# Attention mask added by TensorE in the score banks instead of by VectorE, in a two-layer encoder trunk

## What was changed

The mask, rounded to fp32r, is multiplied by an identity into each score bank, and the score products add to it. VectorE's masking pass goes; one VectorE operation takes the maxima of both banks from PSUM, unscaled, and the scale moves to the maxima and into the exponential, which reads PSUM. The score banks therefore come free only after the exponentials. Of the transposes, the second bank of each odd pair is copied by VectorE instead of ScalarE. ScalarE makes the rounded mask and identity once, ahead of the loop.

```diff
+            act.wait_ge(consts_in, 16)
+            nc.scalar.activation(mask_r[:, :], consts[:, C_MASK:C_MASK + BANK], ACT.Copy).then_inc(mask_ready, 1)
+            nc.scalar.activation(ident_r[:, :], ident, ACT.Copy).then_inc(mask_ready, 1)
...
                     act.wait_ge(maxed, s + 1)
-                    if s >= 3:
-                        act.wait_ge(probs_ready, s - 2)
                     for i in range(4):
-                        nc.scalar.activation(probs[:, k, i, :], probs[:, k, i, :], ACT.Exp,
-                                             bias=neg_max[:, k, i:i + 1], accum_out=row_sum[:, k, i:i + 1])
+                        nc.scalar.activation(probs[:, k, i, :], score_rows(s, i // 2, i % 2), ACT.Exp,
+                                             bias=neg_max[:, k, i:i + 1], scale=HD ** -0.5,
+                                             accum_out=row_sum[:, k, i:i + 1])
...
-                    nc.scalar.activation(pT[:, j % 2, :, :, :].rearrange("p b k t -> p b (k t)"), psum[:, 4:6, :],
-                                         ACT.Copy).then_inc(pT_act, 1)
+                    n = 2 - j % 2
+                    nc.scalar.activation(pT[:, j % 2, 0:n, :, :].rearrange("p b k t -> p b (k t)"),
+                                         psum[:, 4:4 + n, :], ACT.Copy).then_inc(pT_act, 1)
...
-                    if s >= 3:
-                        dve.wait_ge(pT_psum, s - 2)
-                    for b in range(2):
-                        nc.vector.scalar_tensor_tensor(
-                            probs[:, k, 2 * b:2 * b + 2, :].rearrange("p q t -> p (q t)"), bank(2 * (s % 2) + b),
-                            HD ** -0.5, mask[:, 0, :], ALU.mult, ALU.add).then_inc(masked, 1)
-                    for b in range(2):
-                        dve.wait_ge(masked, 2 * s + b + 1)
-                        last = nc.vector.reduce_max(row_max[:, k, 2 * b:2 * b + 2], probs[:, k, 2 * b:2 * b + 2, :], AX.X)
+                    last = nc.vector.reduce_max(row_max[:, k, :].rearrange("p (b q) -> p b q", b=2),
+                                                psum[:, 2 * (s % 2):2 * (s % 2) + 2, :].rearrange(
+                                                    "p b (q t) -> p b q t", t=T), AX.X)
...
+                if s >= 2 and s % 2 and s < PAIRS + 2:
+                    j = s - 2
+                    dve.wait_ge(pT_psum, j + 1)
+                    nc.vector.tensor_copy(pT[:, 1, 1, :, :].rearrange("p k t -> p (k t)"),
+                                          bank(5)).then_inc(pT_dve, 1)
...
                     if s >= 2:
-                        pe.wait_ge(masked, 2 * (s - 1))
+                        pe.wait_ge(exped, s - 1)
+                    for b in range(2):
+                        nc.tensor.matmul(bank(2 * (s % 2) + b), ident_r[:, :], mask_r[:, :], start=True,
+                                         stop=False, skip_group_check=True)
...
-                                                    start=True, stop=True)
+                                                    start=False, stop=True, skip_group_check=True)
...
                     pe.wait_ge(probs_ready, j + 1)
                     if j:
                         pe.wait_ge(pT_act, j)
+                        pe.wait_ge(pT_dve, j // 2)
...
                     pe.wait_ge(pT_act, j + 1)
+                    pe.wait_ge(pT_dve, (j + 1) // 2)
```

More of the change, by code:

```diff
@@ L122, in build @@
         inv_denom = sb("inv_denom", [P, 3, 4], where=attn)
+        mask_r = sb("mask_r", [P, BANK], f32r, where=attn)
+        ident_r = sb("ident_r", [P, P], f32r, where=attn)
         attn.close()
@@ L200, in build @@
         qkT_psum, qkT_act, qkT_dve = sem("qkT_psum"), sem("qkT_act"), sem("qkT_dve")
-        scores, masked, maxed, exped = sem("scores"), sem("masked"), sem("maxed"), sem("exped")
+        mask_ready = sem("mask_ready")
+        scores, maxed, exped = sem("scores"), sem("maxed"), sem("exped")
         probs_ready = sem("probs_ready")
-        pT_psum, pT_act = sem("pT_psum"), sem("pT_act")
+        pT_psum, pT_act, pT_dve = sem("pT_psum"), sem("pT_act"), sem("pT_dve")
         o_psum, o_hi, o_lo = sem("o_psum"), sem("o_hi"), sem("o_lo")
@@ L291, in bank, with score_rows @@
             return psum[:, i, a:b]
+        def score_rows(s, b, qb):
+            return bank(2 * (s % 2) + b, qb * T, qb * T + T)
         def heads_view(ap):
@@ L756, in _ @@
             step(nc.vector.tensor_scalar(neg_sink[:, :], sink[:, :], -1.0, None, ALU.mult))
-            mask = consts[:, C_MASK:C_MASK + 512].unsqueeze(1).broadcast_to([P, 2, 512])
             for s in range(PAIRS + 3):
@@ L776, in _ @@
                     sinks = lambda t: t[:, first:first + 5:4].unsqueeze(2).broadcast_to([P, 2, 2])
-                    step(nc.vector.scalar_tensor_tensor(by_head(neg_max), by_head(row_max), -1.0, sinks(neg_sink),
+                    step(nc.vector.scalar_tensor_tensor(by_head(neg_max), by_head(row_max), -HD ** -0.5, sinks(neg_sink),
                                                         ALU.mult, ALU.min))
@@ L1189, in _ @@
             pe.wait_ge(qkT_dve, 2)
+            pe.wait_ge(mask_ready, 2)
             for s in range(PAIRS + 3):
@@ L1199, in _ @@
                             rows = slice(HD * b, HD * b + HD)
-                            last = nc.tensor.matmul(bank(2 * (s % 2) + b, qb * T, qb * T + T),
+                            last = nc.tensor.matmul(score_rows(s, b, qb),
                                                     qkT[rows, s, qb * P:qb * P + P], qkT[rows, PAIRS + s // 4, :],
-                                                    start=True, stop=True)
+                                                    start=False, stop=True, skip_group_check=True)
                     last.then_inc(scores, 1)
@@ L1228, in _ @@
             pe.wait_ge(o_lo, PAIRS)
-            pe.wait_ge(masked, 2 * PAIRS)
+            pe.wait_ge(exped, PAIRS)
             x_tiles = [lambda kk, tt, i=i: x_cols(2 * i + kk, tt) for i in range(4)]
@@ L1489, in shape_constants @@
         far = np.abs(keys[None, :] - (qb * P + r)[:, None]) > 128
-        c[:, C_MASK + qb * T:C_MASK + qb * T + T] = np.where(far, np.float32(-1e30), np.float32(0))
+        c[:, C_MASK + qb * T:C_MASK + qb * T + T] = np.where(far, np.float32(-2.0 ** 100), np.float32(0))
     inv_freq = np.float32(10000.0) ** (-np.arange(0, HD, 2, dtype=np.float32) / np.float32(HD))
```

## The program it belongs to

```python
q, k, v = split(x @ w_qkv)                      # 16 query heads, 4 key/value heads, 64 wide
q, k = rope(q), rope(k)
s = einsum('bnqkgd,bnjkd->bnkgqj', q, k) * 64 ** -0.5
s = where(abs(kpos - qpos) <= 128, s, -1e30)    # window
m = maximum(max(s, -1), sink)
p = exp(s - m)
p = p / (sum(p, -1) + exp(sink - m))
o = einsum('bnkgqj,bnjkd->bnqkgd', p, v) @ w_o
x = layer_norm(alpha * x + o)
```

## Where the time went without the edit

| | |
|---|---|
| median of 3 runs | 1682.22 us (1681.4 to 1683.9) |
| profiled execution: time / span | 1683.21 / 1681.4 us |
| busy share of the span: TensorE, VectorE, ScalarE | 94%, 70%, 55% |
| first score product to first product of the output projection | 60.54 to 103.21 us |
| busy in the stretch 85 to 95 us: TensorE, VectorE, ScalarE | 6.42, 9.66, 7.65 of 10 us |
| 16 mask operations, 128x512 | 10.2 us, mean 680 ns |
| 16 row-maximum operations, 128x512 | 10.1 us, mean 673 ns |
| one product with a 512-column panel on the chain of waits | 0.23 us |
| granted clock, 60 to 75 us / 75 to 85 us | 0.61 / 0.99 |

### Profiler output for the unedited kernel

One profiled execution on the slowest core, in us unless ns is written; L12 is line 12 of the kernel. 1 busy time (PEld: TensorE's weight loads), 2 busy tenths in 40 slices (PEclk: granted clock), 3 DMA queues, 4 the chain that ended last, 5 costly groups with the idle time before them and its releaser, 6 DMA issues.

```text
span 1681.4 us, 20048 instructions
## 1 busy us (share of the span) xinstructions
PE 1576.1 (94%) x7485; PEld 1275.8 (76%) x7486; DVE 1179.2 (70%) x905; ACT 920.8 (55%) x703; POOL 137.5 (8%) x104
## 2 busy tenths in 40 slices
PE   6788999998878999999997999999999999999993
PEld 5567888878657888888886888888887887887882
DVE  3675454557764888444443888888888888888886
ACT  3544433333232776334333777777777777777772
POOL 0103000004402001000000001001001001001000
PEclk9899999998995999999998999999999999999996
DMA  9336555543533999555554999999999999999991
GB/s 294 99 126 193 187 188 193 182 151 133 165 113 104 347 364 344 192 188 176 185 180 160 331 364 353 380 364 348 380 369 347 375 362 357 378 360 360 372 348 76
DMA packets 190528, 440.86 MB, mean 262 GB/s; under 512 B 11796, under 2 KB 15053, under 8 KB 190480
## 3 DMA queue, kind: packets, MB, share of 16 engines
q1 hardware_dynamic: 182272, 428.79, 72.2%
q0 software_dynamic: 6928, 10.24, 1.8%
q10 hardware_dynamic: 1280, 1.16, 0.3%
HBM read 439.76 MB, written 10.49 MB: 268 GB/s over the span
## 4 chain that ended last, share of the span: by engine, by line
PE 88%; DVE 6%; ACT 1%; issue 1%; POOL 1%; DMA 1%; ACTq 0%; SPq 0%; DVEq 0%; POOLq 0%
PE psum L1091 28%; PE psum L1093 27%; PE psum L1092 27%; PE psum L1260 2%; DVE w_lo L721 2%; POOL tap_mats L447 1%; ACT w_hi L516 1%; PE psum L1454 1%; DMA raw<-in_attn_w_qkv_dram 1%; PE psum L1394 1%; PE psum L1332 1%; DVE probs L767 1%; DVE row_max L772 1%; DVE stats L817 1%; DVE X L831 0%
## 5 line engine op out<-in xcount | busy, mean ns | idle before, releaser
L721 DVE TENSOR_TENSOR w_lo<-raw,w_hi 128x2048 fp32r<-128x2048 f32 x402 | 929.6, 2318 | 330.3 <-ACT w_hi L516 326.1
L516 ACT ACTIVATE w_hi<-raw 128x2048 fp32r<-128x2048 f32 x402 | 768.7, 1915 | 369.9 <-PE psum L1093 338.0
L1091 PE MATMUL psum<-w_hi,xg_hi 128*128 128x512 f32 x1008 | 405.7, 402 | 9.1 <-issue 8.7
L1093 PE MATMUL psum<-w_hi,xg_lo 128*128 128x512 f32 x1008 | 400.7, 398 | 0.0
L1092 PE MATMUL psum<-w_lo,xg_hi 128*128 128x512 f32 x1008 | 398.5, 395 | 0.0
L1091 PE MATMUL psum<-w_hi,hT_hi 128*128 128x512 f32 x616 | 244.8, 397 | 4.8 <-DVE hT_lo L859 4.8
L1093 PE MATMUL psum<-w_hi,hT_lo 128*128 128x512 f32 x616 | 244.2, 396 | 0.0
L1092 PE MATMUL psum<-w_lo,hT_hi 128*128 128x512 f32 x616 | 243.9, 396 | 0.0
L1091 PEld LDWEIGHTS psum<-w_hi,xg_hi 128*128 128x128 f32 x1008 | 190.4, 189 | 57.5 <-issue 10.9
L1093 PEld LDWEIGHTS psum<-w_hi,xg_lo 128*128 128x128 f32 x1008 | 190.1, 189 | 46.4
L1092 PEld LDWEIGHTS psum<-w_lo,xg_hi 128*128 128x128 f32 x1008 | 190.6, 189 | 44.3
(11 more groups left out here) (172 smaller groups left out, 1021.8 us busy)
## 6 DMA issues: line engine op xcount, KB each, us to landing
raw<-in_moe_w_gate_dram SPq DMA_DIRECT2D x114, 1024.0 KB, 6.2
raw<-in_moe_w_up_dram SPq DMA_DIRECT2D x112, 1024.0 KB, 6.1
raw<-in_moe_w_down_dram SPq DMA_DIRECT2D x112, 1024.0 KB, 6.0
raw<-in_ffn_w_gate_dram SPq DMA_DIRECT2D x14, 1024.0 KB, 5.1
raw<-in_ffn_w_up_dram SPq DMA_DIRECT2D x14, 1024.0 KB, 5.0
raw<-in_ffn_w_down_dram SPq DMA_DIRECT2D x14, 1024.0 KB, 4.9
raw<-in_conv_pw_w_dram SPq DMA_DIRECT2D x12, 1024.0 KB, 5.0
raw<-in_attn_w_qkv_dram SPq DMA_DIRECT2D x6, 1024.0 KB, 16.0
```

Of the source, the lines that this page charges most:

```text
L516: nc.scalar.activation(w_hi[:, n0 % SPLIT, :], raw[:, n0 % RAW, :], ACT.Copy).then_inc(hi_ready, 1)
L721: nc.vector.tensor_tensor(w_lo[:, n0 % SPLIT, :], raw[:, n0 % RAW, :], w_hi[:, n0 % SPLIT, :].bitcast(fp32), ALU.subtract).then_inc(lo_rea ...
L1091: nc.tensor.matmul(o, st[0], mv[0], start=start, stop=False)
L1093: return nc.tensor.matmul(o, st[1], mv[0], start=False, stop=stop)
```

## Measured

The edit hardly moved the run time (-0.18%).

The changed kernel takes 1680.62 us, the kernel before 1683.35 us, both as medians of 20 runs: a ratio of 0.9982, with a 95% interval of 0.9975 to 0.999, so 2.7 us less. The same program measured again, against further runs of the kernel before, came to 1680.37 against 1682.99 us, ratio 0.9984 (0.9975 to 0.9993).

The account below looks back on a forecast made before the run. VectorE was taken to bound the attention loop before, with three engines nearly even after; 3.5 to 4 us saved in the last five steps, about 1.1 us lost at the tail, net about 2.6: 1679.6 us, range 1676.8 to 1682.6.

Parts of the forecast that it names:

- VectorE bounds the loop before: Attention loop before the change: VectorE sets the pace, 4.56 us a step, busy 9.66 of 10 us.
- a step takes 3.8 us: Attention loop after the change: 3.8 us a step, with VectorE about 3.7, TensorE about 3.65 and ScalarE near 3.5.
- VectorE's step: Attention loop: without the 1.20 us mask pass, with 0.35 us of copy on average, VectorE needs about 3.7 us.
- TensorE's mis-sized term: Attention loop: TensorE's own work of about 3.2 us gains two mask products of 0.23, about 3.65 us a step.
- 3.5 to 4 us over the last five steps: Attention loop: steps of 3.8 us in roughly the last five steps save 3.5 to 4 us.
- the start brings no gain: First pairs of the loop: low clock, added mask products and the third pair's wait, so no gain is counted.
- The loss that was foreseen: Start of the loop: scores of the third pair now wait for the first exponentials; no separate size given.
- the tail costs 1.1 us: Last division to projection: about 1.1 us more than the 5.43 us before.
- this queue: Loop's end: division 1.15, small residue 0.35, panel split 2.28 and VectorE's copy 0.69 us come ahead of the last product.
- what follows did move with the loop: After the attention loop: what follows is bound by TensorE and should move with the net gain of about 2.6 us.

## Review

### Why the prediction came out right, and where its terms were off

**The main cause.** The mask pass, 1.20 us a step on VectorE, set the pace of the attention loop. With the mask added by TensorE in the score banks, the last four steps from one pair's row maxima to the next fell from 4.57 to 3.88 us each (18.27 to 15.52 us in sum), and the first three from 11.25 to 8.58 us together, or to 9.76 in an execution with a low clock there. The tail gives back up to 2.0 us. Measured: 1680.62 against 1683.35 us, ratio 0.9982 (0.9975 to 0.999), at a forecast of 1679.6 us, 2.6 us less than the 1682.2 us known then.

**That VectorE bounds the loop before: right.** From the first mask pass to the eighth row maxima the chain of waits of the kernel before holds VectorE alone. Two of its executions took 11.24 and 11.25 us for the first three steps and 18.27 us each for the last four; the third step took 4.23 us at a granted TensorE clock of 0.69 and 4.24 at 0.87. Over the whole span TensorE is busy 94%, but in this stage it is VectorE that counts. The Trainium skill (Perfetto Trace Analysis, Optimization Strategy) says that the most-contended engine can change over a kernel's regimes; the trace agrees: TensorE was busy 9.95 of 15 us in the loop before, VectorE 14.58.

**That a step takes 3.8 us: right in size, but not by the engine that was put first.** The prediction gave VectorE 3.7 us a step and TensorE 3.65, with two mask products of 0.23 us each, and took 3.8 because the engines lay so close. The busy times of TensorE, its weight loads, VectorE, ScalarE and GpSimd over 15 us, in the middle of the loop before (its second execution) and after:

```profile
76.00:91.00 15.00, 9.95 (x76) 6.57 (x77) 14.58 (x45) 12.04 (x39) 0.00 (x0) 1.00 0.00 0
```

```profile
72.00:87.00 15.00, 14.89 (x106) 9.23 (x103) 13.74 (x40) 12.21 (x45) 0.00 (x0) 1.00 0.00 0
```

TensorE has next to no idle time left: its mask products take 0.33 us each on the chain of waits, 0.66 a step, and its own work comes to 3.77 us, which is the pace. With the mask products left out, steps of 3.32 and 3.92 us took turns, 3.62 on average, with VectorE operations one behind the other on the chain of waits; so VectorE's step was sized well. That TensorE's mis-sized term ended at the 3.8 us forecast is in part luck. The gain was put at 3.5 to 4 us over the last five steps, and that came true: from the third to the eighth row maxima it went from 22.50 us to 18.51, and to 18.96 in the execution with the low clock.

**That the start brings no gain: this step failed.** The prediction counted nothing for the first pairs, because the clock was low there, the mask products come on top and the third pair's scores wait for the first exponentials. But VectorE set the pace there as well. The two steps from the first to the third row maxima took 7.01 us before, and after the change 5.59 at full clock and 6.19 in an execution with a low clock from 66.9 to about 70.6 us: 0.8 to 1.4 us less. Ahead of the first maxima, with the transposes at full clock, it was 0.6 us less. The loss that was foreseen is there, TensorE waiting for the first exponentials before the third pair's scores, but it is 2.12 us once, and the shorter VectorE steps of the first pairs outweigh it.

**That the tail costs 1.1 us: right in kind, too small.** From the eighth row maxima to the projection it went from 8.23 to 10.25 us (in a second execution of the kernel before, at a granted clock of 0.82 there, it was 9.53). The timeline of the changed kernel there (start us, length us, idle before in brackets):

```profile
92.09 0.42 DVE L800 TENSOR_TENSOR xT_lo<-psum,xT_hi 128x256 fp32r<-128x256 f32 x1 [0.45 <-ACT xT_hi L571]
92.43 2.28 DVE L730 TENSOR_TENSOR w_lo<-raw,w_hi 128x2048 fp32r<-128x2048 f32 x1
...
94.62 0.68 DVE L795 COPY pT<-psum 128x512 f32<-128x512 f32 x1
...
95.41 1.08 PE L1237 MATMUL psum<-pT,v 128*64 128x256 f32 x8 [1.56 <-issue]
```

ScalarE's half of the last transposes was copied by 93.47 us, but VectorE's half stands behind the panel split of 2.28 us, so the last product starts at 95.41. The prediction named this queue, but left out the 0.45 us for which VectorE waits ahead of its residue. With all copies back on ScalarE, it took 5.43 us instead of 6.94 from the last division to the projection, and the kernel 1678.85 us instead of 1680.37: the copy is 1.5 of the 2.0 us. The rest comes ahead of the last division, which starts 3.31 us after the eighth row maxima instead of 2.80, as ScalarE starts the last exponentials 0.85 us behind these maxima instead of 0.19.

**The sum.** The last five steps brought the 3.5 to 4 us that were counted, the first pairs 0.8 to 1.4 us that weren't, with 0.6 more ahead of them at equal clock, and the tail cost 0.9 us more than counted. These errors partly cancel; that the total came so near 2.6 us with terms that were off is in part luck.

**What stays open.** From the transposes to the projection the profiles show 46.1 to 46.6 us before and 40.8 to 43.2 after, 2.9 to 5.8 us less, while the medians lie 2.7 us apart (1.7 to 4.2 by the interval). Both profiles of the changed kernel are of executions faster than its median. From the projection to the end of the span they took 1577.9 us, the two of the kernel before 1578.2 and 1579.4: there what follows did move with the loop, as was forecast. Idle products in TensorE's waits kept its clock up through the changed loop, but in the kernel before only at the start of it, and didn't clearly widen the distance: 1682.8 against 1679.8 us. In the profile of the changed kernel with idle products this stage took 40.80 us, but 275.5 instead of 272.7 us went by between the projection and the convolution, with a fall of the clock at 357 us that the other profiles don't show. The convolution then waited for a transfer, and from the projection to the end it was 1583.6 us. Whether an earlier end of the loop makes such losses more frequent, or they are chance, these few profiles don't tell.

### What to carry to other kernels

Before work is taken off the engine that paces a loop, add up the step of each other engine: the loop goes no lower than the next one, here 3.8 us of TensorE behind 4.57 us of VectorE. Size what the new work costs on the engine that takes it over: here a mask product took 0.33 us where 0.23 had been read from another product. Then walk through the last turn of the loop in program order, since what is moved to an in-order engine can stand there behind work that used to be harmless; here a copy behind a 2.28 us panel split cost 1.5 us and brought the step nothing. A profile is one execution: here two profiles of one program differ by 2.4 us in the changed stage alone, nearly as much as the whole gain of 2.7.

### What the runs showed of the hardware that was not expected

After the same wait of 2.53 us ahead of the transposes, TensorE ran on at 2.4 GHz in one profile of each kernel and fell to 1.2 GHz in the other (granted clock 1.00 against 0.67 or 0.51 from 57 to 60 us; the 20 transposes took 2.38 against 3.21 and 3.70 us). The kernels with all copies on ScalarE and with the mask products left out fell there too, so it is four of six profiles. With the wait filled down to 0.50 us the clock was 1.00 over the transposes in both profiles; two are few to show that the filling did it. At the end of the kernel before's loop the clock fell in two of three profiles (one of them with idle products) and stayed at 1.00 in the third: from the eighth row maxima to the projection it took 9.53 and 9.52 us against 8.23. The exponentials from PSUM took 479 ns, from SBUF 497.
